# The even layer's input norm: its scalar per token applied before the projection, or to the projected tiles

## The chip, the cores and the metric

The kernel runs on one core of a Trainium2 chip. The core has a matrix engine (TensorE, PE in the profile; PEld is its loading of weights), a vector engine (VectorE, DVE), an activation engine (ScalarE, ACT), a general one (GpSimd, POOL) and one that mainly issues transfers (SyncE, SP). Each runs its own instructions strictly in order and waits on semaphores for the others. The metric is the device time in microseconds (us) of one execution.

## The reference

One step of a two-layer model on 320 tokens (256 of a prompt, 64 of a sample) with 1024 features. Each layer is half a feed-forward block, a mixing block and another half feed-forward block. What the change touches is how the even layer's mixing block opens:

```python
def _rmsnorm(x, g):
    xf = x.astype(jnp.float32)
    y = xf * lax.rsqrt(jnp.mean(xf * xf, axis=-1, keepdims=True) + EPS)
    return (y * g.astype(jnp.float32)).astype(x.dtype)
...
h = _rmsnorm(x, prm['mix_norm'][i])
...
q, k, v, qi, ki, wi, qb, kb, vb, rb, ab = _split(h @ w_in, EVEN_SIZES)
```

The eleven pieces feed two groups of heads. q, k, v, qi, ki and wi go to an attention that picks for each query its best keys by an index score (from qi, ki, wi) and attends to those; q and k are normalized per head. qb, kb, vb, rb and ab go to a gated linear attention: ab gives the gates, kb and vb build the states, qb reads them, and rb gates what comes out. Keys, values and index keys of 512 earlier tokens come from caches for the sample.

## The kernel before

Activations stay on the chip, transposed: `xT` holds 8 blocks of 128 features by 320 tokens. A product in full precision is made of three matmuls: weights and activations are each split in a rounded high part and the rest, and PE computes high times high, high times low and low times high (L614 to L616 in the feed-forward blocks, L738 to L740 in the even projection, L719 to L721 in the odd one). ACT copies the high part of the weights out of the loaded buffer (`split_mix`, L1400), POOL subtracts to get the low part (`split_mix`, L2576), two halves per tile.

The norm has a sum over features. POOL adds the squares of each `xT` block as the feed-forward block updates it (`squares_of`, L2561), PE sums over partitions with a matmul by ones (`norm`, L609), and ACT makes `rstd`, the scalar per token, by a logarithm and an exponential (`root`, L1364; each with a table load).

In the feed-forward blocks and in the odd layer the projection is fed with `xT` times the norm's weights (`open_stage` on ACT, L1426, and `low_parts` on DVE, L1886), and `rstd` is multiplied to what comes out. The even layer is different. PE first transposes the cached keys (L751 to L754, 20 transposes), then makes the norm's sum (L609); ACT evacuates the transposes and makes `rstd`; then DVE makes 8 blocks of `h32_even` = x times weights times `rstd` (L1868), ACT copies each block's high part (`h_high`, L1421), DVE subtracts (L1872), and PE's first tile takes the blocks as they come (`h_ready`).

`project_in` (L726) makes the projection in 14 loads of two tiles each, t = 0 to 27, 24 matmuls a tile: qi (0, 1), ki with wi (2), ab (3), q (4 to 7), k (8 to 11), qb (12, 13), kb (14, 15), vb (16 to 19), v (20 to 23), rb (24 to 27). A tile goes to PSUM bank t mod 4, so tile t waits until tile t-4 is evacuated (`ev_evac`); ACT evacuates all of them into `pr`. Between the loads PE does work of the key selection: the turn of ki and wi (L786, after load 1), raw scores for the prompt's later chunks (L794, after load 2), their weighing (L801, after load 3), the other raw scores (after load 4) and their weighing (after load 5), sums of squares for the head norms (L832, after loads 7 and 9), and the gates (L838, after load 11).

DVE's program in that time (`even`, L1997): the norm's blocks, then copies for the index scores (L2003 to L2022), then rounds of "eight largest, then strike them out" (`take8`, L2029 and L2030) on the scores of the first weighing (8 rounds) and of the second (8 rounds, 5 rounds, and 5 more), with the scaling of q by the head norm (L2061) in front of the last 5, then of k (L2069), then the gates (L2074 to L2088), then logits. POOL's program there: the low parts of the weights; two memsets after tile 1 (L2601, L2602), a third after the last tile (L2608), then stores. ACT's exponentials for the gates (L1536) wait for DVE's L2086 and L2088, and everything that follows on ACT stands behind them.

## Time and profile before

| | us |
|---|---|
| median of 3 runs | 1484.78 (1484.17 to 1486.86) |
| profiled execution, device time | 1483.85 |
| its span, first to last instruction | 1482.1 |
| end of the first feed-forward block on PE | 249.3 |
| first tile of the even projection complete, tile 1 begins | 265.5 |
| last tile of the even projection complete | 375.65 |
| output projection of the even layer begins | 451.9 |
| granted clock of PE, mean | 0.979 |

A position is in us from the span's first instruction. A row of the timeline gives start, duration, engine, line, operation, and in brackets how long the engine had been idle and what released it; "x8" is eight instructions merged. Matmuls are pipelined, so the spacing of starts tells PE's pace, and a duration is longer than that. A row of the stretches gives the busy time of each engine and the granted clock of PE as a share of full speed.

### The profile page before, as it was taken

What the parts mean: (1) busy time and instruction counts of PE and PEld (TensorE: products, weight loads), DVE (VectorE), ACT (ScalarE), POOL (GpSimd) and SP (SyncE); (2) the same over time, 40 slices, a digit from 0 to 9 for tenths busy, and PEclk for the clock granted to TensorE, in tenths of its full rate; (3) what the DMA queues carried; (4) which work ended last, traced back from release to release, by engine and by line L of the source; (5) the groups of instructions that cost most, each with busy time, mean ns of one, the idle gap of its engine ahead of it and who ended that gap; (6) DMA issues with size and microseconds to landing.
All of it is one profiled execution on the core that took longest, in us unless ns stands there. A gap on an engine that the chain in (4) does not pass through costs nothing.

```text
span 1482.1 us, 25338 instructions
## 1 busy us (share of the span) xinstructions
PE 1427.7 (96%) x9753; PEld 1391.3 (94%) x9753; DVE 877.1 (59%) x1394; ACT 602.1 (41%) x989; POOL 356.7 (24%) x339
## 2 busy tenths in 40 slices
PE   7999998999879999999999999999999989999998
PEld 7999997999869999999999999989999779999998
DVE  5666643477755766655666665667575455666642
ACT  5333323446633533332433332458433544333322
POOL 4000024567205200003100003536766233000000
PEclk9999999999979999999999999999999999999999
DMA  7655950343402455775355585122121222555751
GB/s 193 180 152 142 286 154 7 112 141 115 129 0 75 125 156 154 184 185 132 98 158 143 156 228 153 57 86 81 63 86 58 88 86 73 157 159 150 184 148 44
DMA packets 324028, 188.23 MB, mean 127 GB/s; under 512 B 10954, under 2 KB 321352, under 8 KB 323964
## 3 DMA queue, kind: packets, MB, share of 16 engines
q1 hardware_dynamic: 322080, 183.22, 44.9%
q0 software_dynamic: 1216, 3.98, 1.0%
q8 instruction: 43, 0.70, 0.2%
q10 hardware_dynamic: 668, 0.15, 0.1%
q14 instruction: 21, 0.17, 0.0%
HBM read 183.22 MB, written 4.11 MB: 126 GB/s over the span
## 4 chain that ended last, share of the span: by engine, by line
PE 89%; DVE 5%; ACT 4%; issue 2%; DMA 0%; ACTq 0%
PE PS L614 21%; PE PS L616 21%; PE PS L615 21%; PE PS L719 2%; PE PS L721 2%; PE PS L720 2%; PE PS L1174 2%; PE PS L1157 2%; PE PS L738 1%; PE PS L692 1%; PE PS L739 1%; PE PS L740 1%; PE PS L693 1%; PE PS L694 1%; DVE RA L2061 1%
## 5 line engine op out<-in xcount | busy, mean ns | idle before, releaser
L614 PE MATMUL PS<-h_hi,w_parts 128*128 128x320 f32 x1408 | 437.8, 311 | 7.2 <-DVE h_lo L1890 4.4
L616 PE MATMUL PS<-h_hi,w_parts 128*128 128x320 f32 x1408 | 435.9, 310 | 0.0
L615 PE MATMUL PS<-h_lo,w_parts 128*128 128x320 f32 x1408 | 435.8, 310 | 0.0
L614 PEld LDWEIGHTS PS<-h_hi,w_parts 128*128 128x128 f32 x1408 | 265.1, 188 | 9.0 <-issue 7.2
L615 PEld LDWEIGHTS PS<-h_lo,w_parts 128*128 128x128 f32 x1408 | 265.1, 188 | 0.3
L616 PEld LDWEIGHTS PS<-h_hi,w_parts 128*128 128x128 f32 x1408 | 265.0, 188 | 0.0
L1320 ACT ACTIVATE w_parts<-gu 128x1024 fp32r<-128x1024 f32 x176 | 176.6, 1051 | 159.2 <-PE PS L616 155.3
L614 PE MATMUL PS<-act_hi,w_parts 128*128 128x320 f32 x704 | 217.7, 309 | 0.0
L616 PE MATMUL PS<-act_hi,w_parts 128*128 128x320 f32 x704 | 217.5, 309 | 0.0
L615 PE MATMUL PS<-act_lo,w_parts 128*128 128x320 f32 x704 | 217.5, 309 | 0.0
L1878 DVE TENSOR_TENSOR w_parts<-gu,w_parts 128x1024 fp32r<-128x1024 f32 x176 | 209.1, 1229 | 3.7 <-ACT w_parts L1320 3.5
L2583 POOL TENSOR_TENSOR w_mix<-gu,w_mix 128x512 fp32r<-128x512 f32 x116 | 153.4, 1333 | 112.9 <-ACT w_mix L1320 112.6
L1320 ACT ACTIVATE w_parts<-dn 128x1408 fp32r<-128x1408 f32 x64 | 84.8, 1373 | 183.5 <-PE PS L616 183.5
L614 PEld LDWEIGHTS PS<-act_hi,w_parts 128*128 128x128 f32 x704 | 132.2, 188 | 0.0
L615 PEld LDWEIGHTS PS<-act_lo,w_parts 128*128 128x128 f32 x704 | 132.2, 188 | 0.0
L616 PEld LDWEIGHTS PS<-act_hi,w_parts 128*128 128x128 f32 x704 | 132.1, 188 | 0.0
L1436 ACT ACTIVATE rs<-rs 128x320 f32<-128x320 f32 x88 | 41.5, 472 | 204.4 <-DVE rs L1903 204.4
L1878 DVE TENSOR_TENSOR w_parts<-dn,w_parts 128x1408 fp32r<-128x1408 f32 x64 | 118.3, 1888 | 7.2 <-ACT w_parts L1320 7.1
L2571 POOL TENSOR_TENSOR RB<-xT 128x320 f32<-128x320 f32 x5 | 3.6, 719 | 486.5 <-DVE xT L1922 472.7
L1909 DVE TENSOR_TENSOR rs<-rs,PS 128x320 f32<-128x320 f32 x88 | 42.9, 487 | 127.6 <-PE PS L616 127.2
L1320 ACT ACTIVATE w_mix<-gu 128x512 fp32r<-128x512 f32 x116 | 72.0, 630 | 113.9 <-PE PS L721 61.0
L1918 DVE TENSOR_TENSOR rs<-PS,RB 128x320 f32<-128x320 f32 x32 | 15.7, 491 | 146.8 <-PE PS L616 146.8
(387 smaller groups left out, 2368.3 us busy)
## 6 DMA issues: line engine op xcount, KB each, us to landing
gu<-in_ffn_w_gate SPq DMA_DIRECT2D x88, 512.0 KB, 4.0
gu<-in_ffn_w_up SPq DMA_DIRECT2D x88, 512.0 KB, 5.2
dn<-in_ffn_w_down SPq DMA_DIRECT2D x32, 1408.0 KB, 7.0
gu<-in_od_w_in SPq DMA_DIRECT2D x32, 512.0 KB, 4.9
gu<-in_ev_w_in SPq DMA_DIRECT2D x26, 512.0 KB, 4.7
dn<-in_ev_w_out SPq DMA_DIRECT2D x4, 1024.0 KB, 5.6
dn<-in_od_w_out SPq DMA_DIRECT2D x4, 1024.0 KB, 5.5
RB<-bias_rows POOLq DMA_DIRECT2D x2, 576.0 KB, 6.2
```

The source lines that it names most:

```text
L614: mm(out, w_hi, hi, start=first, stop=False)
L615: mm(out, w_hi, lo, start=False, stop=False)
L616: return mm(out, w_lo, hi, start=False, stop=last)
L719: mm(out, w_hi, h_hi[:, k, :], start=(k == 0), stop=False)
L720: mm(out, w_hi, h_lo[:, k, :], start=False, stop=False)
L721: ins = mm(out, w_lo, h_hi[:, k, :], start=False, stop=(k == KT - 1))
L1157: ins = mm(bank(4)[:, p * P:(p + 1) * P], level[:, c, p, :], uT[:, c, p, :], start=True, stop=True)
L1320: return act_(out, in_, ACT.Copy, scale=scale)
L1436: act_(tanh_g[:, slot, :], gated[:, slot, :], ACT.Tanh, scale=0.5).then_inc(tanh_done, 1)
L1878: tt(w_parts[:, slot, 1, w], raw[:, slot, w], w_parts[:, slot, 0, w].bitcast(F32), ALU.subtract)\
L1909: tt(gated[:, slot, :], gated[:, slot, :], bank(2 * slot + 1, T), ALU.mult).then_inc(act_done, 1)
L2583: po.tensor_tensor(mix_parts(n, t)[:, 1, w].rearrange("p (k c) -> p k c", k=4), raw[:, 4 * half:4 * half + 4, :], mix_parts(n, t)[:, 0, w] ...
```

## The change

The even layer takes the form of the odd one. ACT makes the high parts from `xT` times the norm's weights in `open_stage`, behind each update of `xT`, and DVE the low parts in `low_parts`, seven before the last residual of the first feed-forward block and one behind it. `h32_even`, DVE's `norm` and ACT's `h_high` go away; the low parts lie at another address, and buffers move for it. On POOL, the first two tiles' weight splits move ahead of the last squares, and the two memsets move behind tiles 2 and 3. On PE, the norm's matmul moves behind tile 0, and the transposes of the cached keys move behind tiles 1 and 3, in banks 4 to 6.

What comes out of the projection is multiplied by `rstd` according to its kind. Tiles 0 and 1 (qi) are copied as before without it. Tiles 2 to 15 are no longer copied by ACT but multiplied from PSUM into `pr` by DVE (`scaled_tiles`, a new semaphore `ev_scaled`), the two kb tiles by the square of `rstd`, which also carries vb's; these 14 multiplications are placed at points of DVE's program among the selection's rounds. vb (16 to 19) is copied without it. v (20 to 23) gets it where ACT evacuates its transposed rows, as a scale per partition (`rcol`, from three more transposes on PE and two small copies on DVE). rb (24 to 27) gets it from POOL, one multiplication of 128x1280 in place behind the third memset; ACT's use of rb waits for that (`zero`, 4). Of qi no scalar is needed, since it is positive and scales all of a query's scores alike; the same goes for the query's weights, which get it with ki.

The core of the diff:

```diff
-        h32_even = view(RA, 3840, KT, T)
...
+        r_at = n - 1280
...
-        h_lo_even = rounded("h_lo_even", RB_at + bd_at, KT, T)
+        h_lo_even = rounded("h_lo_even", RB_at + l_at, KT, T)
...
+        def evacuated(t):
+
+            if T_KI <= t < T_VB:
+                return s["ev_scaled"], t - T_KI + 1
+            return s["ev_evac"], t + 1 if t < T_KI else t + 1 - (T_VB - T_KI)
...
-            def project_in(n, t, h_lo_, evac):
+            def project_in(n, t, h_lo_):
 
                 for j in range(2):
                     if t + j >= 4:
-                        pe.wait_ge(evac, t + j - 3)
+                        pe.wait_ge(*evacuated(t + j - 4))
+                    if t + j == 1:
+                        norm(NORM_EV)
...
-                pe.wait_ge(x_upd, X_EV + 2)
-
-                pe.wait_ge(caches_in, 16 * 5)
-                for p in range(A_PAIRS):
-                    for kt in range(4):
-                        ins = tr(bank(p)[:, kt * P:(kt + 1) * P], kcn[:, kt, p * P:(p + 1) * P], ident[:, :])
-                    ins.then_inc(s["kct_pe"], 1)
-                for kt in range(4):
-                    ins = tr(bank(7)[0:IDX_D, kt * P:(kt + 1) * P], ipn[:, kt, :], ident[:, :])
-                ins.then_inc(s["kct_pe"], 1)
-                norm(NORM_EV)
-                pe.wait_ge(s["kct_evac"], 5)
                 for l in range(len(EV_LOADS)):
-                    project_in(GU_EV + l, 2 * l, h_lo_even, s["ev_evac"])
+                    project_in(GU_EV + l, 2 * l, h_lo_even)
+                    if l == 0:
+                        cached_keys(0)
+                        cached_keys(1)
                     if l == 1:
                         key_token_rows()
+                        cached_keys(2)
+                        cached_keys(3)
+                        cached_index_keys()
                     if l == 2:
...
+            def cached_keys(p):
+                if p == 0:
+                    pe.wait_ge(x_upd, X_EV + 2)
+                    pe.wait_ge(caches_in, 16 * 5)
+                if p >= 2:
+                    pe.wait_ge(s["kct_evac"], p - 1)
+                for kt in range(4):
+                    ins = tr(bank(4 + p % 2)[:, kt * P:(kt + 1) * P], kcn[:, kt, p * P:(p + 1) * P], ident[:, :])
+                ins.then_inc(s["kct_pe"], 1)
+
+            def cached_index_keys():
+                for kt in range(4):
+                    ins = tr(bank(6)[0:IDX_D, kt * P:(kt + 1) * P], ipn[:, kt, :], ident[:, :])
+                ins.then_inc(s["kct_pe"], 1)
+
             def key_token_rows():
 
-                pe.wait_ge(s["ev_evac"], T_KI + 1)
+                pe.wait_ge(norm_rstd, NORM_EV + 1)
+                for i in range(3):
+                    rows = P if i < 2 else TS
+                    tr(bank(7)[0:rows, 204 + i * 8:212 + i * 8], rstd[0:8, i * P:i * P + rows], ident[0:8, 0:8])
+                pe.wait_ge(*evacuated(T_KI))
...
-            def h_high(r, h32):
-                for k in range(KT):
-                    sc.wait_ge(h_made, k + 1)
-                    copy(h_hi[:, k, :], h32[:, k, :]).then_inc(h_hi_done, 1)
...
-                for p in range(A_PAIRS):
+                open_stage(C_MIX, X_EV)
+                root(NORM_EV)
+
+                def cached_keys_out(p):
                     sc.wait_ge(s["kct_pe"], p + 1)
-                    copy(kcT[:, p, :], bank(p)).then_inc(s["kct_evac"], 1)
-                sc.wait_ge(s["kct_pe"], 5)
-                copy(kiT[0:IDX_D, TP:TP + PAST], bank(7)[0:IDX_D, :])
-                copy(kiT[IDX_D:P, TP:TP + PAST], bank(7)[0:IDX_D, :]).then_inc(s["kct_evac"], 1)
-                root(NORM_EV)
-                h_high(NORM_EV, h32_even)
+                    copy(kcT[:, p, :], bank(4 + p % 2)).then_inc(s["kct_evac"], 1)
+
+                def cached_index_keys_out():
+                    sc.wait_ge(s["kct_pe"], 5)
+                    copy(kiT[0:IDX_D, TP:TP + PAST], bank(6)[0:IDX_D, :])
+                    copy(kiT[IDX_D:P, TP:TP + PAST], bank(6)[0:IDX_D, :]).then_inc(s["kct_evac"], 1)
+
                 for l, tiles in enumerate(EV_LOADS):
                     for j, done in ((0, gu_half), (1, gu_done)):
                         t, w = 2 * l + j, tiles[j][1]
                         if t + 2 < N_EV:
                             split_mix(GU_EV + l + 1, t + 2)
+                        if T_KI <= t < T_VB:
+                            continue
...
+                    if l == 0:
+                        cached_keys_out(0)
+                        cached_keys_out(1)
+                    if l == 1:
+                        cached_keys_out(2)
+                        cached_keys_out(3)
+                        cached_index_keys_out()
...
-                    copy(dst[0:n_, i, :], bank(bk)[0:n_, :]).then_inc(s[name + "tok_evac"], 1)
+                    scale = (rcol[0:n_, i:i + 1],) if name == "v" else ()
+                    copy(dst[0:n_, i, :], bank(bk)[0:n_, :], *scale).then_inc(s[name + "tok_evac"], 1)
...
+                    sc.wait_ge(s["zero"], 4)
...
-            def norm(r, gain, h32, h_lo_):
-
-                wait_rstd(r)
-                for k in range(KT + 1):
-                    if k < KT:
-                        stt(h32[:, k, :], xT[:, k, :], cols[:, gain + k:gain + k + 1], rstd, ALU.mult, ALU.mult)\
-                            .then_inc(h_made, 1)
-                    if k:
-                        ve.wait_ge(h_hi_done, KT * r + k)
-                        tt(h_lo_[:, k - 1, :], h32[:, k - 1, :], h_hi[:, k - 1, :].bitcast(F32), ALU.subtract)\
-                            .then_inc(h_ready, 1)
...
                 split(f, dn, 1, FT + KT - 1, 0)
                 residual(0, KT - 2, 0)
+                if f == 0:
+                    low_parts(NORM_EV, C_MIX, range(KT - 1), h_lo_even)
...
                 residual(1, KT - 1, 0)
+                if f == 0:
+                    low_parts(NORM_EV, C_MIX, (KT - 1,), h_lo_even)
...
-                norm(NORM_EV, C_MIX, h32_even, h_lo_even)
-
-                ve.wait_ge(s["ev_evac"], 3)
+                def scaled_tiles(*tiles):
+                    for t in tiles:
+                        w = EV_LOADS[t // 2][t % 2][1]
+                        ve.wait_ge((gu_half, gu_done)[t % 2], GU_EV + t // 2 + 1)
+                        by = square if T_KB <= t < T_KB + 2 else rstd
+                        tt(pr[0:w, t, :], bank(t % 4, T)[0:w, :], by[0:w, :], ALU.mult).then_inc(s["ev_scaled"], 1)
+
+                wait_rstd(NORM_EV)
+                scaled_tiles(2, 3)
+                ve.wait_ge(*evacuated(1))
+                ve.wait_ge(*evacuated(2))
...
+                cp(rcol[:, 0:2], bank(7)[:, 204:220].rearrange("p (a c) -> p a c", a=2)[:, :, 0])
+                cp(rcol[0:TS, 2:3], bank(7)[0:TS, 220:221])
...
+                tt(square, rstd, rstd, ALU.mult)
...
+                scaled_tiles(4, 5, 6, 7)
...
+                scaled_tiles(8, 9, 10, 11)
...
-                take8(workY, TOP_P // 8)
+                take8(workY, TOP_P // 16)
+                scaled_tiles(12)
+                take8(workY, TOP_P // 8 - TOP_P // 16)
                 penalty(pen1, workY[0:CH, 0:128])
+                scaled_tiles(13, 14)
 
                 left = TOP_S // 8 - TOP_P // 8
                 take8(workY, left // 2)
+                scaled_tiles(15)
...
-            squares_of(NORM_EV, X_EV)
-            for t in range(N_EV):
+            def first_even_weights():
+                for t in range(2):
+                    split_mix(GU_EV, t)
+
+            squares_of(NORM_EV, X_EV, first_even_weights)
+            for t in range(2, N_EV):
                 split_mix(GU_EV + t // 2, t)
-                if t == 1:
-
+                if t == 2:
                     po.memset(view(RA, 2560, 1280), 0.0).then_inc(s["zero"], 1)
+                if t == 3:
                     po.memset(view(RA, 0, 2560), 0.0).then_inc(s["zero"], 1)
...
             po.wait_ge(gu_done, GU_EV + len(EV_LOADS))
             po.memset(view(RB, bd_at, 3840), 0.0).then_inc(s["zero"], 1)
+            po.wait_ge(*evacuated(N_EV - 1))
+            po.tensor_tensor(pr[:, T_RB:T_RB + 4, :], pr[:, T_RB:T_RB + 4, :], rstd.unsqueeze(1).to_broadcast([P, 4, T]),
+                             ALU.mult).then_inc(s["zero"], 1)
```

## Rows read from the trace of the kernel before

**Rows 1.** The page: TensorE's busy time, and one costly group.
```profile
PE 1427.7 (96%) x9753; PEld 1391.3 (94%) x9753; DVE 877.1 (59%) x1394; ACT 602.1 (41%) x989; POOL 356.7 (24%) x339
...
L2583 POOL TENSOR_TENSOR w_mix<-gu,w_mix 128x512 fp32r<-128x512 f32 x116 | 153.4, 1333 | 112.9 <-ACT w_mix L1320 112.6
```
**Rows 2.** Stretches: us, busy PE, PEld, DVE, ACT, POOL, PEclk, DMA, GB/s.
```profile
249.30:264.90 15.60, 8.08 (x43) 6.74 (x41) 7.67 (x17) 10.42 (x19) 9.75 (x8) 0.78 0.22 67
...
283.86:336.00 52.14, 52.14 (x338) 48.31 (x337) 31.70 (x74) 22.95 (x47) 32.05 (x27) 1.00 0.41 123
...
375.65:386.25 10.60, 8.96 (x74) 8.67 (x72) 9.67 (x25) 8.09 (x21) 3.30 (x1) 1.00 0.66 213
```
**Rows 3.** Timeline of PE: start us, us, line, operation [idle before <-releaser].
```profile
249.15 0.31 PE L616 MATMUL PS<-act_hi,w_parts 128*128 128x320 f32 x1
250.57 1.97 PE L751 MATMUL PS<-ident,RB 128*128 128x128 f32 x16 [1.11 <-DVE xT L1922]
...
252.81 0.70 PE L609 MATMUL PS<-RB,ones 128*128 128x320 f32 x2
259.77 0.60 PE L738 MATMUL PS<-h_hi,w_mix 128*128 128x320 f32 x1 [6.26 <-DVE h_lo_even L1872]
...
266.03 0.30 PE L738 MATMUL PS<-h_hi,w_mix 128*128 128x320 f32 x1
...
269.55 0.31 PE L738 MATMUL PS<-h_hi,w_mix 128*128 128x320 f32 x1
...
276.59 0.35 PE L786 MATMUL PS<-ident,RB 68*128 68x68 f32 x3
...
283.86 1.68 PE L794 MATMUL PS<-RB,RA 128*128 128x256 f32 x8
...
326.92 2.32 PE L832 MATMUL PS<-RA,RB 128*128 128x320 f32 x8
```
**Rows 4.** The chain that ended last, around the scalar: start us, us, what.
```profile
251.27 2.52 ACT RB L1320 x5
...
257.54 0.48 ACT RB L1362
```
**Rows 5.** Timelines of ACT and DVE where the odd layer opens.
```profile
953.21 0.56 ACT L1320 ACTIVATE h_hi<-xT,cols 128x320 fp32r<-128x320 f32 x1 [9.98 <-DVE xT L1922]
...
942.11 9.59 DVE L1890 SCALAR_TENSOR_TENSOR h_lo<-xT,cols,h_hi 128x320 fp32r<-128x320 f32 x7
...
953.80 0.55 DVE L1890 SCALAR_TENSOR_TENSOR h_lo<-xT,cols,h_hi 128x320 fp32r<-128x320 f32 x1 [0.63 <-ACT h_hi L1320]
```
**Rows 6.** Timelines of DVE and POOL: the odd layer's own scaling of a tile.
```profile
1018.69 0.48 DVE L2250 TENSOR_TENSOR PS<-PS,RB 128x320 f32<-128x320 f32 x1
...
1018.17 3.00 POOL L2583 TENSOR_TENSOR w_mix<-gu,w_mix 128x512 fp32r<-128x512 f32 x2
```
**Rows 7.** Timelines of DVE and POOL in the even layer's selection of keys.
```profile
312.84 0.69 DVE L2047 COPY RA<-PS 64x512 f32<-64x512 f32 x1 [9.04 <-PE PS L801]
...
314.01 0.76 DVE L2029 MAX8 RB<-RA 128x8 f32<-128x576 f32 x1
...
327.22 0.27 DVE L2034 TENSOR_SCALAR RB<-RA 64x128 f32<-64x128 f32 x1
...
344.02 11.19 DVE L2061 SCALAR_TENSOR_TENSOR RA<-RB,cols,rs 64x320 f32<-64x320 f32 x8 [8.06 <-issue]
...
344.53 11.85 POOL L2583 TENSOR_TENSOR w_mix<-gu,w_mix 128x512 fp32r<-128x512 f32 x8 [6.21 <-ACT w_mix L1320]
```
**Rows 8.** Timelines of POOL, DVE and ACT after the projection.
```profile
375.88 3.30 POOL L2608 MEMSET RB<- 128x3840 f32 x1 [4.57 <-PE PS L740]
...
379.11 0.82 DVE L2086 TENSOR_TENSOR rs<-RA 128x640 f32<-128x640 f32 x1
379.86 0.82 DVE L2088 TENSOR_TENSOR rs<-RA 128x640 f32<-128x640 f32 x1
...
380.71 0.74 ACT L1536 ACTIVATE rs<-rs 128x640 f32<-128x640 f32 x1 [2.50 <-DVE rs L2088]
```

More of the change, by code:

```diff
@@ L225, in build @@
         pr = view(RB, n, N_EV, T); n += N_EV * T
-        kcT = view(RB, n, A_PAIRS, 512); n += 2048
-        kiT = view(RB, n, TP + NK_S); n += TP + NK_S
+        qm = view(RB, n, B_PAIRS, T); n += 640
         l_at = n
@@ L233, in build @@
         kl_bd = view(RB, n, B_PAIRS, NCH, P); n += 1280
+        r_at = n - 1280
         Sgs = view(RB, n, 6, B_PAIRS, P); n += 6 * B_PAIRS * P
+        kcT = view(RB, n, A_PAIRS, 512); n += 2048
+        kiT = view(RB, n, TP + NK_S); n += TP + NK_S
         kwtok = view(RB, n, 3, 68); n += 204
@@ L239, in build @@
         top8 = view(RB, n, 8); n += 8
-        qm = view(RB, n, B_PAIRS, T); n += 640
+        rcol = view(RB, n, 3); n += 3
         pen3 = view(RB, n, 256); n += 256
@@ L250, in build @@
         ktok = view(RB, 0, 3, 512)
-        rX3 = view(RB, l_at, 2, 256)
-        rX2 = view(RB, l_at + 512, 2, 192)
-        rYS = view(RB, l_at + 896, 2, NK_S)
-        rY1 = view(RB, l_at + 2048, 2, 128)
+        rX3 = view(RB, r_at, 2, 256)
+        rX2 = view(RB, r_at + 512, 2, 192)
+        rYS = view(RB, r_at + 896, 2, NK_S)
+        rY1 = view(RB, r_at + 2048, 2, 128)
         gB = view(RA, 6400, B_PAIRS, T)
@@ L344, in build @@
         ev_wo = tuple((rounded(f"ev_wo_hi{i}", at, 2048), rounded(f"ev_wo_lo{i}", at + 2048, 2048))
-                      for i, at in enumerate((RB_at + bd_at + 320, RA_at)))
+                      for i, at in enumerate((RB_at + bd_at + 2560, RA_at)))
         od_o_lo = rounded("od_o_lo", hT_at, KT, T)
@@ L387, in build @@
             "scaled", "tanh_done", "act_mid", "act_done", "act_split"))
-        hi_done, lo_done, h_hi_done, h_made = sem("hi_done"), sem("lo_done"), sem("h_hi_done"), sem("h_made")
+        hi_done, lo_done, h_hi_done = sem("hi_done"), sem("lo_done"), sem("h_hi_done")
         mix_hi, mix_lo, mix_half = sem("mix_hi"), sem("mix_lo"), sem("mix_half")
@@ L464, in build @@
         NORM_EV, NORM_OD = 1, 4
-        names = ("ev_evac kct_pe kct_evac kw_pe kw_evac idx_prep raw raw_used comb comb_used qk_read gspread "
+        names = ("ev_evac ev_scaled kct_pe kct_evac kw_pe kw_evac idx_prep raw raw_used comb comb_used qk_read gspread "
                  "gnormed dwi_ready hsq hsum qk_rstd q_ready k_ready gate_pe gate_used g_neg g_ln g_args "
@@ L791, in raw_scores_x @@
                 pe.wait_ge(s["idx_prep"], 1)
+                pe.wait_ge(s["kct_evac"], 4)
                 for b, bk in ((3, 4), (2, 5)):
@@ L811, in raw_scores_y @@
             def raw_scores_y():
+                pe.wait_ge(s["kct_evac"], 5)
                 for p in range(IDX_PAIRS):
@@ L987, in gla_and_attention @@
                 scores(2)
-                pe.wait_ge(s["ev_evac"], N_EV)
+                pe.wait_ge(*evacuated(N_EV - 1))
                 token_rows("v", (0, 1, 2), T_V, s["vtr"])
@@ L1515, in even @@
                         for p in range(4):
-                            sc.wait_ge(s["ev_evac"], T_Q + p + 1)
+                            sc.wait_ge(*evacuated(T_Q + p))
                             act_(sqE[:, p, :], pr[:, T_Q + p, :], ACT.Square).then_inc(s["hsq"], 1)
@@ L1884, in split, with low_parts @@
                     split_half(f, raw, slot, c, i, j)
-            def low_parts(r, gain, tiles):
+            def low_parts(r, gain, tiles, h_lo=h_lo):
                 for k in tiles:
```

## The prediction

> **What bounds the kernel now.** First the page [rows 1]: PE is busy 96% of the span, so only a place where PE stands still can give much, and the even layer's opening is one. The table of stretches [rows 2] shows it: from 249.30 to 264.90, between the feed-forward block and the steady projection, PE is busy 8.08 of 15.6 us at a mean clock of 0.78; from 283.86 to 336.00 it is busy all 52.14 us at full clock, and there PE alone sets the pace. From 375.65 to 386.25, behind the projection, PE has gaps again (8.96 of 10.60) and DVE has few (9.67): there the end is set by DVE and ACT.
>
> The timeline of PE [rows 3] tells what the opening waits for. The last matmul of the feed-forward block starts at 249.15, the cached keys are turned from 250.57, the norm's sum is made at 252.81, and then PE is idle for 6.26 us until DVE has the first block, because the exponential that makes `rstd` ends only at 257.54 + 0.48 = 258.0 [rows 4]. The first tile then follows DVE's blocks, at first at the lower clock. A steady tile takes 269.55 - 266.03 = 3.52 us, 24 matmuls at 0.147 us [rows 3].
>
> **The change, part by part.** *The opening.* I compare two fixed points: the end of the feed-forward block, 249.15 + 0.15 = 249.3, and the first raw scores after tile 5, at 283.86 [rows 3]. Before: 34.6 us. After, PE has in that stretch six tiles, 6 x 3.52 = 21.1; 20 transposes, 252.81 - 250.57 = 2.2; the norm's sum, 0.7; the turn of ki, 0.35, and the three added transposes, at most as much again [rows 3]. Together 24.7 us if nothing waits, a gain of 9.9.
>
> What could wait: block 7 of tile 0. It needs the last residual (done before 250.57, since that released the transposes [rows 3]), then ACT's high part and DVE's low part, which in the odd layer end 953.80 + 0.55 - 953.21 = 1.14 us after the update [rows 5]: 251.7. PE comes to block 7 at 249.3 + 7/8 x 3.52 = 252.4, so 0.7 us are in hand. The other seven low parts stand on DVE ahead of that residual. In the odd layer seven took 9.59 us beside POOL's splits [rows 5]; one down product of 66 matmuls takes 66 x 0.147 = 9.7 us, so they about fit, and here POOL has four splits beside them. I count 0, at most 1.
>
> The norm's sum was ready at 252.81 at the latest, since no idle time stands before it [rows 3]; tile 0 ends at 252.8, so PE doesn't wait there. The four splits now ahead of the last squares on POOL, 4 x 1.48 = 5.9 us beside DVE [rows 7], fit in the 9.7 us between two updates, and the transfer of the third load's weights, which waits for them, only comes earlier. Its scalar then is off PE's path, but ACT's `root` stands in front of tile 2's weights: ACT is free at 258.0 at the latest, as before [rows 4], and POOL then needs 1.33 us for the first half [rows 1]. PE arrives at 252.8 + 0.7 + 3.5 + 0.9 (eight transposes) = 257.9. In the worst case that is 2 us of waiting, and if ACT is done 2 us sooner, none. The two memsets behind tiles 2 and 3 cost POOL about 1.1 and 2.2 us (3840 elements take 3.30 [rows 8]), against 3.52 - 2 x 1.33 = 0.85 us of slack per tile and the 1.3 us or so of transposes that PE does between: 0 to 1 us. For all of these waits I take 0.2, near the lower end, since five copies of cached keys, 2.52 us, stood on ACT between PE's transposes and the scalar [rows 4], and now stand behind it. Gain of the opening: **9.7 us** (7 to 10).
>
> *DVE's fourteen multiplications.* Each reads PSUM and one operand of SBUF and writes SBUF; the odd layer's own scaling of that size took 0.48 us, in the midst of POOL's two splits of 1018.17 to 1021.17 [rows 6]. Fourteen cost 6.7 us, and what DVE loses (16 operations of the old norm) came before. They lie where DVE was idle: 9.04 us before the second weighing's scores, 8.06 us before the scaling of q [rows 7]. The tight place is tile 19, which waits for tile 15's evacuation behind 13 rounds. From 312.84 DVE has copies up to 314.01, 8 rounds in 13.2 us (327.22 - 314.01), two operations of the penalty, 0.5, five rounds more at 1.65, and four multiplications, 2.0: 25.1 us [rows 7]. PE, from the same point, has tiles 12 to 15, the sums of squares, 2.3 [rows 3], and tiles 16 to 18: 7 x 3.52 + 2.3 = 26.9 us. So 1.8 us are in hand, the selection hides the evacuations, and the gain reaches the scaling of q, which waits for ACT's head norm and so for PE. If each multiplication took what an operation on two SBUF operands takes beside POOL, 11.19/8 = 1.40 us [rows 7], PE would stand 1.8 us at tile 19. Cost taken: 0. ACT's copies go away, 14 of them, and nothing waited for those.
>
> The transposed rows of v get their scalar inside a copy that ACT makes anyway: 0. The added copies and the square on DVE, under 2 us, stand before the first weighing, in idle time: 0.
>
> *POOL's multiplication of rb.* It starts when the third memset ends, 375.88 + 3.30 = 379.18, shifted like everything else [rows 8]. No row has this form; by the splits, 1.33 us for 512 elements [rows 1], 1280 take about 3.2 us, or 3.7 at the 1.48 us they take beside DVE [rows 7]. It is itself hidden: rb is used only behind the outputs of the linear attention. But at 379.11 and 379.86 DVE makes the two arguments of the gates' exponentials, from two SBUF operands each, and ACT's idle time before 380.71 ended with the second [rows 8]. Rows 7 show what happens to such operations beside POOL's: eight of q's scalings took 11.19 us while POOL made eight splits in 11.85, one behind each. So I let the second argument stand behind the whole multiplication: **3.2 us** on the chain, from 0 (both arguments pass first) to 4.5 (both stand behind a slow one).
>
> The Trainium skill, page "SBUF — State Buffer", section "Who interferes with whom", speaks against this part of the change: a DVE instruction with two SBUF inputs and a POOL instruction that reads SBUF take turns by an exclusive lock, held for the whole instruction, while one that only writes doesn't contend. By that rule the memset in this place cost nothing and the multiplication costs its full length; if the two shared in small pieces instead, the delay would be about the same two operations stretched threefold, some 3 us too. It also says that an instruction with one SBUF input outside the two-port modes doesn't contend, which the 0.48 us of rows 6 bears out.
>
> **Sum.** -9.7 + 3.2 = -6.5 us. The profiled execution took 1483.85 (span 1482.1), 0.9 below the median of the three; it would come to 1477.4, and the median from 1484.78 to **1478.3**.
>
> **The rivals.** *A, no hold.* If POOL's multiplication starts after the second argument, or they don't hold each other, all of the opening stays: 1484.78 - 9.7 = 1475.1. For it: the memset ends only 0.07 us after the first argument starts. Against: rows 7. 15%.
>
> *B, the clock.* With ACT 3.2 us late, PE stands idle longer between its scores and the turning of the values. In rows 2, the stretch with 6.26 us of idle time ran at 0.78 of the full clock, 15.6 x 0.22 = 3.4 us lost; from 375.65 to 386.25, with shorter gaps, it stayed at 1.00. A fall there would cost up to 3.4 us, where PE comes onto the chain: 1478.3 to 1481.7, typically 1480.5. 20%.
>
> *C, late evacuations or weights.* DVE's multiplications at 1.4 us, or POOL and ACT late for tiles 2 to 4: 2 to 4 us given back, 1480 to 1482. Rows 6 speak against the first. 8%.
>
> *D, slower.* POOL's multiplication in place with a repeated operand might be much slower than a split of the same size. Each microsecond of it stands on the chain; from 9.7 us on it eats all of the gain, which is three times the splits' rate. At 13 us the kernel takes 1488. Against: the splits, also strided, run at 2.6 ns an element. 3%.
>
> *E, the change doesn't do what it says.* If tile 0 still begins only when `rstd` is there, for whatever waits in front of it on PE's queue, nothing is gained and the hold stays: 1488. Against: in the new order nothing on PE ahead of tile 0 depends on it. 4%.
>
> **How the numbers follow.** The forecast has 50%. Two runs of this kernel can be told apart from about 0.2%, 3 us. The forecast, A, most of B and half of C are faster by more than that: 0.86; the rest of B and C and part of E fall within: 0.08; slower: 0.06. The range takes in A and B with the bounds of the opening and the hold: 1474.6 to 1481.8.
>
> **What would show it.** In the new trace PE should pass from the last down product to tile 0 with no idle time and at full clock, and the raw scores should start about 24.9 us after the feed-forward block's end; tile 19 should not wait for DVE; the scaling of q should still follow ACT, with some 6 us of idle time on DVE before it; POOL's multiplication should take 3 to 4 us, and the second argument should end with it. A wait of PE at tiles 2 to 5 for POOL, or a fall of the clock near the turning of the values, would make the forecast too low; arguments that pass unhindered, too high.

## The result, and the profile after

| | us | ratio to the kernel before, 95% interval |
|---|---|---|
| kernel before, median of 11 executions | 1485.46 | |
| changed kernel, median of 11 executions | 1483.05 (1480.21 to 1484.82) | 0.9977 [0.9966, 0.9987] |
| its profiled execution, device time (span) | 1484.82 (1483.1) | |

The change is faster, by 0.23% or 3.4 us (1.9 to 5.1 by the interval), about half of the forecast's 6.5 us, and 1483.05 lies above the forecast's range. The profiled execution of the changed kernel is the longest of its eleven, 1.8 us above the median; that of the kernel before, 1483.85, is shorter than each of its eleven. So the two profiles show where time goes, and not the difference of the medians.

First the opening. The changed kernel's page has this line of PE's busy time, which answers to [rows 1]:

```profile
PE 1434.8 (97%) x9756; PEld 1399.2 (94%) x9756; DVE 892.8 (60%) x1403; ACT 597.8 (40%) x975; POOL 361.9 (24%) x340
```

The table of stretches of the changed kernel, columns as in [rows 2]:

```profile
249.30:265.00 15.70, 15.70 (x107) 15.29 (x107) 2.18 (x5) 9.73 (x16) 10.18 (x9) 1.00 0.29 79
249.30:336.00 86.70, 86.43 (x566) 80.99 (x565) 54.05 (x116) 43.16 (x75) 54.28 (x43) 1.00 0.41 123
376.00:386.00 10.00, 5.26 (x27) 4.89 (x27) 9.48 (x21) 10.00 (x34) 2.59 (x4) 0.71 0.38 132
386.00:396.00 10.00, 9.76 (x52) 9.29 (x52) 5.05 (x12) 1.49 (x3) 0.00 (x0) 0.61 0.01 2
```

The timeline of PE of the changed kernel, which answers to [rows 3]; the last four rows are for further below:

```profile
249.26 0.31 PE L623 MATMUL PS<-act_hi,w_parts 128*128 128x320 f32 x1
249.41 0.31 PE L747 MATMUL PS<-h_hi,w_mix 128*128 128x320 f32 x1
...
252.93 0.70 PE L616 MATMUL PS<-RB,ones 128*128 128x320 f32 x2
...
274.11 1.67 PE L817 MATMUL PS<-RB,RA 128*128 128x256 f32 x8
...
336.21 0.38 PE L747 MATMUL PS<-h_hi,w_mix 128*128 128x320 f32 x1 [0.48 <-POOL w_mix L2626]
...
379.49 1.82 PE L880 MATMUL PS<-ident,RB 128*128 128x128 f32 x10 [3.59 <-ACT RB L1344]
382.57 2.37 PE L887 MATMUL PS<-ident,RB 128*128 128x128 f32 x10 [1.25 <-DVE RB L2248]
384.73 4.37 PE L895 MATMUL PS<-RB 128*128 128x64 f32 x20
388.89 4.58 PE L902 MATMUL PS<-RB 128*128 128x128 f32 x20
```

PE goes from the last down product to the first tile without a pause and at full clock (15.70 of 15.70 us, against 8.08 of 15.6 at 0.78 in [rows 2]). The first raw scores start at 274.11 instead of 283.86 [rows 3]: 9.75 us earlier. From the end of the feed-forward block, 249.26 + 0.15 = 249.41, it is 24.70 us to them instead of 34.56. The 0.27 us that PE loses up to 336.00 are the first part of the wait of 0.48 us for POOL's weights that ends at 336.21; the kernel before has the same one:

```profile
345.95 0.38 PE L738 MATMUL PS<-h_hi,w_mix 128*128 128x320 f32 x1 [0.48 <-POOL w_mix L2583]
```

Then the turning of the values, behind the projection: the last four rows of PE above, and POOL, DVE and ACT of the changed kernel, which answer to [rows 8] (the first row to [rows 6]):

```profile
310.87 0.49 DVE L2029 TENSOR_TENSOR RB<-PS,RB 128x320 f32<-128x320 f32 x1
...
366.13 3.30 POOL L2655 MEMSET RB<- 128x3840 f32 x1 [4.58 <-PE PS L749]
369.39 3.56 POOL L2657 TENSOR_TENSOR RB<-RB 128x1280 f32<-128x1280 f32 x1
...
369.36 0.83 DVE L2129 TENSOR_TENSOR rs<-RA 128x640 f32<-128x640 f32 x1
370.11 3.53 DVE L2131 TENSOR_TENSOR rs<-RA 128x640 f32<-128x640 f32 x1
...
373.67 0.74 ACT L1568 ACTIVATE rs<-rs 128x640 f32<-128x640 f32 x1 [5.21 <-DVE rs L2131]
```

The memset starts 9.75 us earlier than in [rows 8], so the whole gain of the opening has come this far. Then DVE's second argument takes 3.53 us instead of 0.82 and ends at 373.64, 0.7 us behind POOL's multiplication; ACT waits 5.21 us instead of 2.50, and PE stands idle for 3.59 us ahead of the turning of the values. In the kernel before the same four groups of PE ran like this (its timeline):

```profile
386.25 1.31 PE L856 MATMUL PS<-ident,RB 128*128 128x128 f32 x10 [1.65 <-ACT RB L1320]
389.32 1.28 PE L863 MATMUL PS<-ident,RB 128*128 128x128 f32 x10 [1.76 <-ACT RB L1320]
390.44 2.34 PE L871 MATMUL PS<-RB 128*128 128x64 f32 x20
393.23 2.50 PE L878 MATMUL PS<-RB 128*128 128x128 f32 x20 [0.44 <-ACT RB L1320]
```

The two long groups (the last two rows) take 4.37 and 4.58 us after and 2.34 and 2.50 before: PE's clock has fallen from 2.4 to 1.2 GHz, and the stretches above show it, with means of 0.71 and 0.61.

The spans can be cut at fixed points of PE's timeline. The first row gives the time from the start of the span, each other number the time from the point above it; the last three columns are experiments of the next section. The first row also carries when the first feed-forward block ends, which moves by up to 1.4 us from profile to profile (249.3 to 250.7); from there to the first raw scores it is 24.7 us in every profile of the new opening and 34.6 in every one of the old.

| point on the timeline | before | after | `e11_again` | `e10_held_busy` | `e6_after_gla_busy` |
|---|---|---|---|---|---|
| start of POOL's third memset | 375.88 | 366.13 | 366.49 | 367.19 | 366.43 |
| turning of the values starts | 10.37 | 13.36 | 13.36 | 13.35 | 10.67 |
| second long group ends | 9.48 | 13.98 | 10.67 | 9.48 | 9.48 |
| output projection starts | 56.13 | 55.96 | 56.65 | 57.33 | 56.01 |
| next feed-forward block starts | 31.72 | 32.90 | 31.82 | 31.65 | 31.68 |
| its norm's sum | 7.94 | 8.86 | 7.92 | 9.27 | 9.27 |
| end of the span | 990.58 | 991.91 | 992.69 | 990.03 | 989.96 |

From before to after: -9.75 at the memset, +2.99 for the hold (the time by which DVE's second argument, kept waiting, delays the chain), +4.50 for the four groups of PE, -0.17, +1.18 and +0.92 up to and at the next two openings, +1.33 in the rest: +1.0 us, which is 1483.1 - 1482.1, where the medians differ by -2.4. The rest beyond the norm's sum has no code of the change; it lies between 989.9 and 992.7 in the profiles of this study, before and after alike, and was not traced further.

### The profile page after: what moved, and what is told of

Same layout as the page of the kernel before. It is cut to its first block, busy times and chain, and to the rows that moved or that the text cites. A ratio compares the mean times of both kernels' runs of the same rounds, so it can differ in the third digit from the quotient of the medians.

```text
span 1483.1 us, 25344 instructions
## 1 busy us (share of the span) xinstructions
PE 1434.8 (97%) x9756; PEld 1399.2 (94%) x9756; DVE 892.8 (60%) x1403; ACT 597.8 (40%) x975; POOL 361.9 (24%) x340
## 4 chain that ended last, share of the span: by engine, by line
PE 90%; DVE 5%; ACT 3%; issue 1%; DMA 0%; ACTq 0%
PE PS L621 21%; PE PS L622 21%; PE PS L623 21%; PE PS L726 2%; PE PS L727 2%; PE PS L728 2%; PE PS L1198 2%; PE PS L1181 2%; PE PS L747 1%; PE PS L699 1%; PE PS L748 1%; PE PS L749 1%; PE PS L700 1%; PE PS L701 1%; DVE RA L2104 1%
```

## The experiments

The theory after the first look: the opening gave what was forecast, the multiplication took about 3 us of it on the chain, as forecast, and the rest went to a fall of PE's clock that the longer wait set off. The rivals: the multiplication costs something else, or somewhere else; the loss lies further on.

**1. A write in place of the multiplication** (`e1_write_only`).

```diff
...
-            po.tensor_tensor(pr[:, T_RB:T_RB + 4, :], pr[:, T_RB:T_RB + 4, :], rstd.unsqueeze(1).to_broadcast([P, 4, T]),
-                             ALU.mult).then_inc(s["zero"], 1)
+            link(po.memset(hT[:, :, :], 0.0))
+            po.memset(hT[:, 0:4, :], 0.0).then_inc(s["zero"], 1)
```

The two waits that the cut leaves out keep ACT and DVE from using `hT` before both writes are done.

> The changed kernel, with POOL's multiplication of rb (128x1280, reads two operands of SBUF) replaced in the same place by two memsets of about the same length in sum, 3.3 us, that only write; rb is left without its scalar, so that part of the output is left out. Theory (the multiplication's reads hold DVE's second gate argument, and the longer idle time of PE then lets its clock fall): the second argument takes 0.8 us again instead of 3.5, PE's idle time before the turning of the values is under 2 us, the 20 matmuls of the state updates take 2.5 us instead of 4.6, and the time is about 9.7 us under the kernel before, ratio 0.9935. Rival 1 (POOL being busy there delays the chain whatever it does): as the changed kernel, 0.998. Rival 2 (the hold costs only itself, the slow matmuls have another cause): 2.7 us better than the changed kernel, 0.9965.

Measured: 1476.28 us (1474.76 to 1481.88), ratio 0.9926 [0.9912, 0.9939]. DVE and PE in its timeline:

```profile
370.91 0.82 DVE L2132 TENSOR_TENSOR rs<-RA 128x640 f32<-128x640 f32 x1
372.10 0.42 DVE L2200 TENSOR_REDUCE RB<-RB 128x4 f32<-128x256 f32 x1
372.56 1.10 DVE L2201 TENSOR_SCALAR RB<-RB 128x4 f32<-128x4 f32 x1
...
377.59 1.53 PE L880 MATMUL PS<-ident,RB 128*128 128x128 f32 x10 [1.92 <-ACT RB L1344]
380.67 2.36 PE L887 MATMUL PS<-ident,RB 128*128 128x128 f32 x10 [1.54 <-ACT RB L1344]
382.82 4.37 PE L895 MATMUL PS<-RB 128*128 128x64 f32 x20
```

With POOL as busy but only writing, the argument is back at 0.82 us: the hold is due to what POOL reads. The profiled execution, 1481.88, is the longest of its five by 5.6 us; there the clock fell, against the expectation, although PE's idle times, 1.92 and 1.54 us, are near those of the kernel before, 1.65 and 1.76. The other four were not profiled; the fall can't have cost them as much, since they took 1474.8 to 1476.3.

**2. PE kept busy in the gap** (`e2_busy_gap`).

```diff
                 pe.wait_ge(*evacuated(N_EV - 1))
+                for _ in range(30):
+                    mm(bank(0)[:, 0:64], ident[:, :], ones[:, 0:64], start=True, stop=True)
```

> The changed kernel with 30 more small matmuls on PE (identity by 64 columns of ones, into a bank that nobody reads) in front of the turning of v's rows, about 3.2 us of work, so that the hold stays and PE's idle time behind it is filled from the front. Theory (clock): the second argument still takes 3.5 us, PE's idle time before the turning of the values falls from 3.6 to under 2 us, the granted clock stays at 1.00 there, the state updates take 2.5 us instead of 4.6, and the time is 4 to 5 us under the changed kernel, ratio to the kernel before about 0.995. Rival (the slow matmuls come from what they wait for, not from the clock): no gain, 0.998.

Measured: 1481.55 us (1480.88 to 1481.82), ratio 0.9965 [0.9953, 0.9977]. The clock stayed up in the profile (2.34 and 2.50 us) and the executions lie within 1 us, but the thirty matmuls took 6.6 us, 0.22 each, twice what I had reckoned with. The transposed rows of v started only at 379.33, and that ate most of what the clock gave back. So it points to the clock as the cause of the spread, and does not give its price.

**3. The multiplication alone, in the kernel before** (`e3_mult_alone`).

```diff
...
             po.memset(view(RB, bd_at, 3840), 0.0).then_inc(s["zero"], 1)
+            po.wait_ge(s["ev_evac"], N_EV)
+            po.tensor_tensor(hT[:, 0:4, :], pr[:, T_RB:T_RB + 4, :], rstd.unsqueeze(1).to_broadcast([P, 4, T]),
+                             ALU.mult).then_inc(s["zero"], 1)
```

The cut leaves out a wait of DVE, which uses the place of the product later.

> The kernel before with one thing added: POOL's multiplication of 128x1280 by the scalar per token behind the third memset, its product written to a place that is free then and not used (so nothing of the computation is left out). Theory: the second gate argument takes 3.5 us instead of 0.8, PE is idle over 3 us before the turning of the values, its clock falls, and the kernel before gets 7 us slower, ratio 1.005. Rival (the hold costs itself alone, the clock fall belongs to the new order of the opening): 2.7 us slower, 1.002. Rival (neither costs anything): 1.000.

Measured: 1492.84 us (1492.26 to 1493.76), ratio 1.0042 [1.0029, 1.0056]. DVE and PE in its timeline:

```profile
380.69 3.52 DVE L2088 TENSOR_TENSOR rs<-RA 128x640 f32<-128x640 f32 x1
...
389.78 2.40 PE L856 MATMUL PS<-ident,RB 128*128 128x128 f32 x10 [3.31 <-ACT RB L1320]
```

The same 3.5 us, nearly the same long idle time of PE, and the long groups at 4.37 and 3.91 us: one instruction on POOL reproduces both losses without the rest of the change. In its profile the hold is 2.73 us and the four groups take 3.83 us more than in the kernel before, 6.6 us in all; by the ratio it costs 6.2 us (0.0042 x 1487).

**4. The multiplication behind the stores of v and k** (`e4_later`): the same instruction, moved three lines down in POOL's program.

> The changed kernel, with POOL's multiplication of rb moved behind the stores of v and k, some 14 us later; all of the computation is there. Theory: nothing that DVE makes on the chain reads two operands of SBUF there, so the second argument takes 0.8 us, the clock doesn't fall before the state updates, and the whole gain of the opening stays: 9.7 us under the kernel before, ratio 0.9935. Rival (a hold there meets the next DVE work, the probabilities and masks): 1 to 3 us of it are lost, 0.9945 to 0.9955.

Measured: 1481.26 us (1480.1 to 1482.42), ratio 0.9961 [0.9948, 0.9975]. POOL and DVE in its timeline:

```profile
381.81 2.90 POOL L2661 TENSOR_TENSOR RB<-RB 128x1280 f32<-128x1280 f32 x1
...
380.83 5.14 DVE L2139 SCALAR_TENSOR_TENSOR RB<-RB,RA 64x320 f32<-64x320 f32 x4
```

Of the expected 0.0065 of the time, 0.0039 came. The argument is free, and the hold has only moved: four operations of DVE with two SBUF operands take 5.14 us where they take 1.8 elsewhere in the same stage. The clock fell in its profiled execution too (4.37 and 4.58 us); what the moved hold costs apart from that fall is not separated.

**5. Behind the stores of the states** (`e5_after_gla`): the same instruction behind POOL's stores of `p_gla` and `s_gla`.

> The changed kernel, with POOL's multiplication of rb moved behind the stores of the linear attention's states, where neither DVE nor ACT has a chain that PE waits for. Theory (the multiplication cost the chain the 2.7 us by which it held DVE's second gate argument, and nothing else is wrong with it): the second argument takes about 0.8 us again, no operation of DVE on the chain is held elsewhere, and the time is that of the run with the write-only memsets, 1475 to 1478, ratio 0.992 to 0.994; the stretch before the turning of the values has the idle times of the kernel before (about 1.9 and 1.5 us), so the clock may still fall there in some executions. Rival (rb is wanted so early that a late multiplication makes ACT's function on it late): 1480 or more, with ACT idle on POOL ahead of the gates of the output.

Measured: 1477.79 us (1474.92 to 1482.88), ratio 0.9949 [0.9932, 0.9966]. In its profile the argument takes 0.82 us and the multiplication 2.90 (at 392.71), and nothing waits for it. The theory's band was 1475 to 1478; the executions run on to 1482.88, as in the first experiment. In the profiled one, 1477.28, the long groups took 2.89 and 2.45 us, a fall cut short.

**6. The same, with PE busy** (`e6_after_gla_busy`): the edit of 5, and

```diff
                 pe.wait_ge(*evacuated(N_EV - 1))
+                for _ in range(5):
+                    mm(bank(0)[:, 0:64], ident[:, :], ones[:, 0:64], start=True, stop=True)
...
                 value_turns()
+                pe.wait_ge(s["l_done"], 3)
+                for _ in range(6):
+                    mm(bank(7)[:, 448:512], ident[:, :], ones[:, 0:64], start=True, stop=True)
```

> As the run before it, and PE gets five small matmuls into an unused corner of a bank ahead of the transposed rows of v and six after the turning of the values, whose results nothing reads. Theory (once nothing is held, what is left is the clock, and PE's idle time there alone lets it fall): the two long matmul groups behind the values take 2.34 and 2.50 us as in the kernel before, the runs lie close together at the lower end of the run without them, about 1474.5 to 1476, ratio about 0.992. Rival (the clock's fall there doesn't reach the end, or the added matmuls cost what they save): the same spread and median as the run without them, or later by the matmuls' 2.4 us.

Measured: 1475.21 us (1474.76 to 1476.37), ratio 0.9928 [0.9915, 0.9941]. PE in its timeline:

```profile
377.10 1.31 PE L880 MATMUL PS<-ident,RB 128*128 128x128 f32 x10 [0.87 <-ACT RB L1349]
...
380.17 1.28 PE L887 MATMUL PS<-ident,RB 128*128 128x128 f32 x10 [0.47 <-DVE RB L2253]
381.29 2.34 PE L895 MATMUL PS<-RB 128*128 128x64 f32 x20
384.08 2.50 PE L902 MATMUL PS<-RB 128*128 128x128 f32 x20 [0.44 <-ACT RB L1349]
```

With eleven matmuls whose results nobody reads, the upper executions are gone: the spread falls from 8.0 us (six executions) to 1.6 (five).

**7. The hold kept, PE busier** (`e7_busy_15`): the edit of 6 without that of 5, and with twelve and six matmuls.

> The changed kernel with POOL's multiplication where it was, so that the hold of 2.7 us stays, and twelve small matmuls ahead of the transposed rows of v (about 2.6 us, no longer than PE stood idle there) and six after the turning of the values. Theory (my forecast missed by the clock alone): no fall of the clock, the long groups take 2.34 and 2.50 us, and the time is what the forecast said, 1478 to 1479.5, ratio 0.995. Rival (the missing microseconds are somewhere else): the clock stays up and the time is still 1481 to 1483.

Measured: 1481.15 us (1476.84 to 1484.94), ratio 0.9956 [0.9942, 0.9971]. Not decided by this run: PE still stood idle 1.99 us ahead of the values, the clock fell in the profiled execution (1484.94, groups of 4.37 and 4.58 us), but two of the six took 1476.9 at the highest mean clock, 0.984. Experiment 10 fills that wait too.

**8. The multiplication in four parts** (`e8_four_parts`).

```diff
-            po.tensor_tensor(pr[:, T_RB:T_RB + 4, :], pr[:, T_RB:T_RB + 4, :], rstd.unsqueeze(1).to_broadcast([P, 4, T]),
-                             ALU.mult).then_inc(s["zero"], 1)
+            for i in range(4):
+                ins = po.tensor_tensor(pr[:, T_RB + i, :], pr[:, T_RB + i, :], rstd, ALU.mult)
+            ins.then_inc(s["zero"], 1)
```

> The changed kernel with the multiplication made in four instructions of 128x320, same place, same data. Theory (the hold is by whole instructions): DVE's second argument comes in behind one part, about 0.8 us, so that it takes 1.2 to 1.8 us instead of 3.5; the gain of the hold comes back in part, 1.5 to 2.3 us, and the time is 1479.5 to 1481.5 where the clock falls. Rival (the two engines share the memory in small pieces, and the second argument is stretched for as long as POOL reads): the second argument still takes 3 us or more and the time is that of the changed kernel, 1483.

Measured: 1479.88 us (1479.1 to 1480.61), ratio 0.9958 [0.9945, 0.997]. POOL and DVE in its timeline:

```profile
370.38 4.60 POOL L2658 TENSOR_TENSOR RB<-RB 128x320 f32<-128x320 f32 x4
...
371.11 1.48 DVE L2131 TENSOR_TENSOR rs<-RA 128x640 f32<-128x640 f32 x1
```

The argument waits for one part, not for four: 1.48 us instead of 3.53, and POOL takes 4.60 instead of 3.56. They take turns by whole instructions; sharing in small pieces would have kept the argument at 3 us. The clock fell for a while in this profile too (first long group 3.15 us).

**9 to 12** ran side by side on one chip. **9** is the kernel before with the eleven matmuls of experiment 6 (`e9_before_busy`):

> The kernel before with the same eleven small matmuls (five ahead of the transposed rows of v, six after the turning of the values) that took the changed kernel with the late multiplication to 1475.2. Theory (these matmuls repair what the change broke; the kernel before had lost little there): its lower end stays at 1484, its upper executions come down, the median is 1484 to 1485, ratio 0.998 to 1.000. Rival (the small matmuls are a gain of their own, whatever the kernel): 1480 to 1482, ratio 0.996 or lower.

Measured: 1484.91 us (1483.8 to 1487.34), ratio 0.9991 [0.998, 1.0001]. PE in its timeline:

```profile
250.59 0.31 PE L616 MATMUL PS<-act_hi,w_parts 128*128 128x320 f32 x1
...
285.31 1.67 PE L794 MATMUL PS<-RB,RA 128*128 128x256 f32 x8
...
387.71 1.31 PE L856 MATMUL PS<-ident,RB 128*128 128x128 f32 x10 [0.58 <-ACT RB L1325]
...
391.90 2.34 PE L871 MATMUL PS<-RB 128*128 128x64 f32 x20
394.68 2.50 PE L878 MATMUL PS<-RB 128*128 128x128 f32 x20 [0.44 <-ACT RB L1325]
```

The matmuls change its median by no more than the noise. But its upper executions are gone: beside it the kernel before ran from 1484.03 to 1490.87, and here none lies above 1487.34. So the kernel before, too, seems to lose time to its clock in a part of its executions; none of the slower ones was profiled.

**10** keeps the multiplication in its place and covers the whole gap (`e10_held_busy`):

```diff
                 token_rows("v", (0, 1, 2), T_V, s["vtr"])
+                for _ in range(19):
+                    mm(bank(3)[:, 0:64], ident[:, :], ones[:, 0:64], start=True, stop=True)
                 token_rows("k", (3, 4, 5), T_K, s["ktr"])
                 value_turns()
+                pe.wait_ge(s["l_done"], 3)
+                for _ in range(5):
+                    mm(bank(7)[:, 448:512], ident[:, :], ones[:, 0:64], start=True, stop=True)
```

> The changed kernel, multiplication and hold where they were, with nineteen small matmuls between the transposed rows of v and those of k and five after the turning of the values, so that PE stands idle no longer than a few tenths of a microsecond at a time from the scores to the turned keys. Theory (the forecast's terms hold, and it missed by the clock): second argument 3.5 us, long groups 2.34 and 2.50 us, and the time what the forecast's own sum gives, 1476 to 1478.5 in every execution, ratio 0.993 to 0.995. Rival (another loss sits behind the values): the groups at 2.34 and 2.50 and the time still 1480 or more.

Measured: 1478.02 us (1477.19 to 1479.99), ratio 0.9941 [0.9928, 0.9954]. DVE and PE in its timeline:

```profile
250.34 0.31 PE L623 MATMUL PS<-act_hi,w_parts 128*128 128x320 f32 x1
...
275.18 1.67 PE L817 MATMUL PS<-RB,RA 128*128 128x256 f32 x8
...
371.16 3.52 DVE L2136 TENSOR_TENSOR rs<-RA 128x640 f32<-128x640 f32 x1
...
380.54 1.31 PE L880 MATMUL PS<-ident,RB 128*128 128x128 f32 x10 [0.42 <-ACT RB L1349]
381.69 1.23 PE L1020 MATMUL PS<-ones,ident 128*128 128x64 f32 x10
383.61 1.28 PE L887 MATMUL PS<-ident,RB 128*128 128x128 f32 x10 [0.70 <-DVE RB L2253]
384.73 2.34 PE L895 MATMUL PS<-RB 128*128 128x64 f32 x20
387.52 2.50 PE L902 MATMUL PS<-RB 128*128 128x128 f32 x20 [0.44 <-ACT RB L1349]
```

The hold is all there (3.52 us; the values are turned 13.35 us behind the memset, as after) and the fall is gone (9.48 us, as before). Four of the six executions lie in the expected 1476 to 1478.5; the profiled one, 1479.99, is the longest. Against experiment 9, the kernel before with its clock up at the same place, the medians differ by 1478.02 - 1484.91 = -6.9 us (by the two ratios, 7.4). The two profiles say where: from the end of the feed-forward block (last matmul at 250.59 and 250.34) to the third memset, -9.89 us; the hold, +2.97; the end of that block and every other stage of the table, within 0.3 us; in all 1478.3 - 1485.3 = -7.0. What is left is the forecast's sum. Against the kernel before without added matmuls it is more, 8.8 us by the ratio, since that kernel's slower executions count there.

**11** is the changed kernel again (`e11_again`):

> The changed kernel once more, on the same chip as the other three, for a second profile and for its spread. Theory: executions from 1480 to 1485 again, by how long the clock stays low behind the values and at the openings of the output projection and of the next feed-forward block; a faster execution shows a shorter stretch at the lower clock in one of these three places and the same 3.5 us of the second argument.

Measured: 1483.47 us (1479.84 to 1485.46, 12 executions), ratio 0.9977 [0.9966, 0.9988]. Its profiled execution took 1481.28. PE in that timeline:

```profile
379.85 2.35 PE L880 MATMUL PS<-ident,RB 128*128 128x128 f32 x10 [3.58 <-ACT RB L1344]
...
385.08 3.16 PE L895 MATMUL PS<-RB 128*128 128x64 f32 x20
388.07 2.45 PE L902 MATMUL PS<-RB 128*128 128x128 f32 x20
...
447.17 0.38 PE L699 MATMUL PS<-ev_o_hi,ev_wo_hi 128*128 128x320 f32 x1 [1.83 <-issue]
447.39 0.31 PE L700 MATMUL PS<-ev_o_lo,ev_wo_hi 128*128 128x320 f32 x1
```

The idle time and the hold are the same, but the clock is back up within the first long group, and the fall costs 10.67 - 9.48 = 1.2 us instead of 4.5. Ahead of the output projection the first matmuls still run at full clock (0.31 us), and the fall comes only from 448.3. The two profiles of the same kernel differ by 3.5 us of span, 3.3 of it in these groups.

**12** is experiment 6 with eight more matmuls ahead of the output projection (`e12_busy_twice`):

```diff
                 pe.wait_ge(s["pt_evac"], 8)
+                for _ in range(8):
+                    mm(bank(4)[:, 0:64], ident[:, :], ones[:, 0:64], start=True, stop=True)
                 project_out(DN_EV, X_EV, ev_wo, 0, ev_o_hi, ev_o_lo, 4)
```

> The version with the late multiplication and eleven small matmuls (1475.2), with eight more of them in PE's 1.82 us of idle time ahead of the output projection. Theory: PE runs through that opening, the clock rises 1.5 to 2 us earlier than at 3.1 us behind the projection's first matmul, and 0.5 to 1 us are saved, 1474.3 to 1474.8. Rival (the matmuls run into the projection's start, or the next block's opening takes the gain back): 1475.2 to 1476.

Measured: 1474.17 us (1473.73 to 1475.94), ratio 0.9917 [0.9903, 0.9932], the lowest median of the versions; its interval overlaps that of experiment 6, [0.9915, 0.9941], so a gain over it is not shown. In its profile the output projection runs at full clock from its first matmuls (443.24) and takes 30.29 us to the next block instead of 31.68.

## Why the forecast was wrong

*The opening* was right: forecast 9.7 us with 24.9 from the feed-forward block's end to the raw scores, measured 9.75 with 24.70 and no wait of PE. None of rival C came at tiles 2 to 5: the one wait of PE for POOL's weights, 0.48 us, stands in the kernel before as well, and of DVE's multiplications one kept a weight load waiting for 0.4 us while PE was busy.

*DVE's fourteen multiplications* were right at 0: 0.42 to 0.49 us each, near the 0.48 of [rows 6], and the start of the memset shows that nothing between was late.

*POOL's multiplication of rb* was right in its mechanism and near in size: 3.56 us long, a hold of 3.53 - 0.82 = 2.71 us at the argument and 2.99 at PE, where the forecast took 3.2. The Trainium skill, page "SBUF — State Buffer", section "Who interferes with whom", says that a DVE instruction with two SBUF inputs contends with a POOL instruction that reads SBUF, not with one that only writes it, and that the lock is exclusive. The traces agree, with 3.53 us beside one long instruction, 1.48 beside four short ones and 0.82 beside one that only writes. Rival A, no hold, fell with ACT's wait of 5.21 us.

The step that failed is **the sum's silence on the clock**. It let a wait of PE grow and counted its length alone, so a fall of the clock stood in it at nothing. Rival B had this mechanism and this place, with 20% and "up to 3.4 us"; the price was too low, and by the times the chance was too. In the two profiles of the changed kernel the fall cost 4.5 and 1.2 us at the values. The other executions show only their times: of all 23 none took less than 1479.84, and of the six of experiment 10, whose profile is without the fall, five did. That speaks for a fall in nearly every execution, and not in one of five. The two openings behind vary by about 1 us more (31.65 to 32.90 and 7.92 to 9.27 in the table), the second also where the values lost nothing; how far the change has a part in that stays open. The price was taken from another stretch's mean clock (15.6 x 0.22). What the fall cost here is PE's own work until the clock was up again, at about twice its time (4.37 us for 2.34, 4.58 for 2.50), less the waits that the longer work filled: the four groups at the values take 1.31 + 1.28 + 2.34 + 2.50 = 7.4 us at full clock, and that was the upper bound to read from the trace of before. With it, the range would have reached past 1485.

Without the fall the forecast's sum holds: -9.75 + 2.99 = -6.8 us, and experiment 10 gives -6.9 against experiment 9; both have matmuls added that nobody reads, and differ in the change and in how many these are (24 and 11).

Rivals D (a multiplication of more than 9.7 us) and E (tile 0 still waiting for `rstd`) are excluded by 3.56 us and by the unbroken rows of PE.

## What to carry to other kernels

A wait added in front of PE is priced in two parts: its length on the chain, and the work that PE then does at the lower clock until it rises; where the first part is long enough to make the second possible, the second can be the larger, and the range has to hold both. An operation of POOL that reads SBUF counts at its full length for DVE's operations on two SBUF operands beside it: put it where DVE is off the chain, or cut it, and look where the hold goes (experiment 4 only moved it). A few idle matmuls in a gap of PE are a cheap test of a suspected clock loss, and here, in experiments 6 and 10, the remedy, if they are no longer than the gap (experiment 2's were longer).

## What the runs showed of the hardware that I had not expected

- The length of PE's idle times alone does not decide when the clock falls and how long it stays low. Behind 1.82 to 1.86 us of idle time ahead of the output projection the first matmul took 0.60 or 0.61 us in five profiles (before, after, experiments 6, 9 and 10) and 0.38 in experiment 11, where the lower clock began 1.1 us later. The changed kernel with the same 3.6 us of idle time had its clock back within the first long group in one execution and not before the end of the second in another. And idle times of 1.92 and 1.54 us were enough for a fall (experiment 1, 4.37 us), where the kernel before kept its clock with 1.65 and 1.76.
- A small fp32 matmul of 64 columns took 0.22 us, thirty of them 6.6.
- The turn-taking works both ways: POOL's multiplication took 3.56 us where DVE's first argument was under way as it started, and 2.90 where none was in its way (experiments 4 and 5).
- A write of POOL isn't free for every operation of DVE: beside the memsets of experiment 1 a tiny operation on four elements per partition (L2201) took 1.10 us, where its like takes 0.17, and ended with the second memset (373.66 and 373.63); this was seen once, and a neighbour with one SBUF operand (L2200, 0.42) was not stretched.
